# Two-layer attention and mixture-of-experts encoder: a tenth ring unit, two pick matrices with split gathers, narrow experts in layer 0, eight loads of the input weights

## The chip, the cores and the metric

The kernel runs on one core of a Trainium2 chip. Its engines work side by side and meet at semaphores: TensorE (PE in the rows, with PEld for its weight loads), VectorE (DVE), ScalarE (ACT), GpSimd (POOL) and SyncE (SP), which here issues nearly every DMA. The metric is the device time of one execution in microseconds. Before the change it is 797.21 us, the median of 3 runs (796.92 to 797.81).

## What is computed

All data are float32: 256 tokens of width 1024, two layers. The reference, cut to what matters:

```python
for l in range(DEPTH):                     # 2
    h = rms_norm(x, attn_norm[l])
    u = h @ w_in[l]                        # 1024 x 2080
    x = x + concat(mla(u), swa(u), diff(u)) @ w_out[l]
    h = rms_norm(x, ffn_norm[l])
    x = x + hier_moe(h, ...)               # 4 groups x 8 experts, F = 256
return rms_norm(x, final_norm)

def hier_moe(t):                           # best group, best 2 experts in it
    for g in range(N_GROUPS):
        a = einsum('td,edf->tef', t, w_gate[g]); u = einsum('td,edf->tef', t, w_up[g])
        y = y + einsum('tef,efd->td', silu(a) * u * comb[:, g, :, None], w_down[g])
```

Every expert has tokens, so all 32 experts' weights of both layers must be read: 201 MB of the 234.5 MB that the kernel moves. The kernel computes an expert only for the tokens routed to it. Evaluated on its own inputs, the reference's router gives the fullest expert of layer 0 31 tokens, and the fullest three of layer 1 43, 42 and 35.

## The kernel before

**The ring.** `ring` is SBUF for nine units of 2 MB (`NBUF`, `UNIT`). In the expert stage of a layer SP loads 48 units one after the other (`pass_loads`); `BUF` says which buffer each uses. The first load into a buffer waits for `freed_attn` (the attention stage no longer needs it), each later one for `freed`, counted up by TensorE as it consumes units. During attention the same SBUF holds the input weights `win`, `wup` (units 0 to 4), `rq`, `kpd` (5), `wout` (6, 7), and `hT`, `low`, `vsd` (8). Other scratch, `hA`, `qTs`, `kps`, `qTd`, is allocated apart. The last three units of a layer go to buffers 3 to 5, and then SP goes on with the next layer's input weights.

**The start of a layer.** TensorE turns x (`turn_h`), then runs `project_in` for six output blocks, k by k as the input weights land in five loads (`IN_PARTS`: one, one, two, two, two of the eight k; the 1.1 MB of constants are loaded behind the second). ScalarE and GpSimd make the RMS scales of the low-rank parts and ScalarE writes `low`; TensorE waits for it (`low_ready`), turns it (L581), runs `project_in(6)`, `project_in(7)`, the up-projections (L595, L602) and `project_in(8)`, `project_in(9)`. Attention maps, the output projection and the router follow.

**The expert stage.** Experts come in eight quads of four (`QUAD`), a quad being six units: four of gate and up weights, two of down weights. The tokens of a quad are picked into 128 slots by a 0/1 matrix `pick`: four bins of 32 slots (one per expert, narrow), or, where quads are in `WIDE` (0, 1, 7, that is iterations 1, 3 and 5), pairs of experts sharing 64 slots. A narrow quad's gate/up matmuls use 32 columns of the array each and run four at a time, a wide quad's 64 columns, two at a time. If a bin overflows, the whole layer runs another pass. One iteration of `for i in range(NIT)` on TensorE is:

1. turn `pick` (L806), so that ScalarE can keep `pickT`, and after that VectorE builds the next `pick` in the same place (L1304);
2. `prepare(q + 1, i + 1)`: weights of the slots (L543), then the gather of the next quad's tokens into banks 5 and 4 (L551, two halves of 16 instructions), taken out by VectorE (L1320);
3. `gate_up` (L769, 64 instructions), then silu on ScalarE (L954) and the product on VectorE (L1358);
4. turn the hidden rows (L821), copy them (L957), `project_down` (L783), and scatter-add to x in banks 0 to 3 (`scatter`, L794).

In iteration 0, step 2 stands behind step 3. Ahead of the loop stand the bin ranks (L747 to L751), `prepare` for quad 0 and, earlier, `ident @ x` (L741) into banks 0 to 3. Float32 matmuls appear as two instructions each, so 8 matmuls are "x16".

## Time and profile before

| | before |
|---|---|
| median of 3 runs | 797.21 us |
| the profiled execution | 798.6 us |
| its span, first to last instruction | 796.8 us |
| TensorE busy | 706.3 us (89%) |
| TensorE's granted clock, mean | 0.962 |
| VectorE, ScalarE, GpSimd busy | 216.1, 132.7, 38.2 us |
| DMA: moved, mean rate | 234.53 MB, 294 GB/s |

The page cuts the span into 40 slices of 19.9 us, with the busy share of each engine, TensorE's granted clock and the DMA rate in each. The expert stages are about 195 to 399 us and 584 to 788 us. The span is 1.8 us shorter than the execution it belongs to, and that execution is 1.4 us longer than the median. "Idle before" in a row is the time for which the engine stood still ahead of that work, with what released it.

### The profile page before, as it was taken

To read this page: it belongs to the slowest core of one execution; us is meant where nothing else is said; L and a number is where in the kernel's file an instruction comes from. 1 tells how busy PE (TensorE), PEld (TensorE's weight loads), DVE (VectorE), ACT (ScalarE), POOL (GpSimd) and SP (SyncE) were. 2 spreads that over 40 slices of the span, in tenths; PEclk is the share of its full clock that TensorE was granted. 3 is DMA by queue.
4 is the path that set the end of the run, shared out by engine and by line. 5 is a ranking of instruction groups with operands and counts; after the bars stand their busy time and mean duration, and the time that the engine had idled before them with its cause. 6 is when DMAs were issued, how large, how long until landed. Compare 5 with 4: busy or idle time off the path is not lost.

```text
span 796.8 us, 9500 instructions
## 1 busy us (share of the span) xinstructions
PE 706.3 (89%) x3636; PEld 381.3 (48%) x3636; DVE 216.1 (27%) x706; ACT 132.7 (17%) x378; POOL 38.2 (5%) x81
## 2 busy tenths in 40 slices
PE   6989789996999998998798997989799999989883
PEld 4555556455534434444255655554564344443441
DVE  2031576234211111121121227652521111111113
ACT  1022365001000010000012124630010100000001
POOL 1031000000000000000012200000000000000001
PEclk9999989897999999999999998989889999999998
DMA  9910750234999999999993019002759999999992
GB/s 372 429 59 1 293 234 1 105 143 188 419 429 426 426 428 427 427 429 426 428 425 134 0 67 431 32 12 95 317 204 430 427 428 426 427 429 427 428 427 114
DMA packets 17183, 234.53 MB, mean 294 GB/s; under 512 B 1904, under 2 KB 2032, under 8 KB 2672
## 3 DMA queue, kind: packets, MB, share of 16 engines
q1 hardware_dynamic: 16992, 233.83, 69.8%
q8 instruction: 29, 0.48, 0.2%
q14 instruction: 18, 0.15, 0.1%
q10 hardware_dynamic: 144, 0.07, 0.0%
HBM read 232.85 MB, written 1.05 MB: 294 GB/s over the span
## 4 chain that ended last, share of the span: by engine, by line
PE 75%; DVE 8%; DMA 7%; ACT 4%; issue 2%; POOLq 1%; DVEq 1%; SPq 0%; POOL 0%; ACTq 0%
PE banks L769 18%; PE banks L565 13%; PE banks L783 9%; PE banks L551 8%; PE banks L643 7%; PE banks L794 7%; DMA ring<-expert_units_dram 5%; PE banks L668 3%; DMA ring<-in_w_in_dram 2%; ACT hA L914 1%; PE banks L595 1%; PE banks L602 1%; PE banks L699 1%; PE banks L543 1%; DVE nmax L1157 1%
## 5 line engine op out<-in xcount | busy, mean ns | idle before, releaser
L769 PE MATMUL banks<-ring,shared 128*32 128x512 f32 (+1 forms) x1024 | 154.7, 594 | 1.0 <-DMA ring<-expert_units_dram 1.0
L565 PE MATMUL banks<-ring 128*128 128x384 f32 (+2 forms) x320 | 114.7, 519 | 1.9 <-DMA ring<-in_w_in_dram 1.9
L769 PEld LDWEIGHTS banks<-ring,shared 128*32 128x32 f32 (+1 forms) x1024 | 46.8, 120 | 96.6 <-issue 93.0
L565 PEld LDWEIGHTS banks<-ring 128*128 128x128 f32 x320 | 61.5, 194 | 52.2 <-issue 29.9
L783 PE MATMUL banks<-ring,shared 128*32 128x512 f32 (+1 forms) x512 | 79.3, 595 | 7.6 <-ACT shared L957 3.3
L551 PE MATMUL banks<-shared,x 128*128 128x128 f32 x576 | 73.9, 290 | 0.6 <-DVE slot_rs L1316 0.6
L551 PEld LDWEIGHTS banks<-shared,x 128*128 128x128 f32 x576 | 70.9, 204 | 0.8 <-DVE slot_rs L1316 0.8
L794 PE MATMUL banks<-shared 128*128 128x512 f32 x128 | 59.7, 607 | 3.0 <-DVE shared L1373 1.6
L643 PE MATMUL banks<-ring 128*128 128x512 f32 x128 | 61.3, 621 | 0.0
L1358 DVE SCALAR_TENSOR_TENSOR shared<-shared,cc,banks 128x256 f32<-128x256 f32 x22 | 10.6, 480 | 151.2 <-ACT shared L954 151.2
L783 PEld LDWEIGHTS banks<-ring,shared 128*32 128x32 f32 (+1 forms) x512 | 23.7, 120 | 52.1 <-issue 48.6
L954 ACT ACTIVATE shared<-banks,slot_rs 128x256 f32<-128x256 f32 x22 | 10.4, 474 | 206.7 <-PE banks L769 206.7
L794 PEld LDWEIGHTS banks<-shared 128*128 128x128 f32 x128 | 22.9, 189 | 40.2 <-issue 26.9
L1320 DVE TENSOR_TENSOR shared<-banks,cst 128x512 f32<-128x512 f32 x36 | 24.9, 691 | 51.9 <-PE banks L551 51.9
L643 PEld LDWEIGHTS banks<-ring 128*128 128x128 f32 x128 | 24.6, 202 | 24.2 <-issue 24.0
L1064 DVE SCALAR_TENSOR_TENSOR hA<-banks,rs,cst 128x256 f32<-128x256 f32 (+4 forms) x36 | 11.9, 396 | 74.1 <-ACT ring L870 58.8
L914 ACT ACTIVATE hA<-banks,nmax 128x256 f32<-128x256 f32 x56 | 26.0, 470 | 35.1 <-DVE nmax L1157 35.1
L1304 DVE TENSOR_TENSOR shared<-cst,key 128x128 f32<-128x128 f32 x36 | 8.9, 288 | 79.5 <-PE banks L806 79.4
L976 POOL TENSOR_SCALAR rs<-ssq 128x1 f32<-128x1 f32 x10 | 3.0, 296 | 513.7 <-ACT hA L850 471.5
L679 PE MATMUL banks<-cst,hA 128*128 128x128 f32 x128 | 21.4, 294 | 6.1 <-DVE hA L1180 4.9
L959 ACT COPY shared<-banks 128x512 f32<-128x512 f32 x16 | 9.4, 586 | 91.4 <-PE banks L783 91.4
L1157 DVE TENSOR_REDUCE nmax<-banks 128x2 f32<-128x512 f32 x28 | 19.3, 689 | 19.4 <-PE banks L668 19.3
(185 smaller groups left out, 604.1 us busy)
## 6 DMA issues: line engine op xcount, KB each, us to landing
ring<-expert_units_dram SPq DMA_DIRECT2D x96, 2048.0 KB, 18.0
ring<-in_w_in_dram SPq DMA_DIRECT2D x6, 2080.0 KB, 21.1
ring<-in_w_out_dram SPq DMA_DIRECT2D x4, 2048.0 KB, 32.9
ring<-in_w_in_dram SPq DMA_DIRECT2D x4, 1040.0 KB, 15.8
ring<-in_w_up_dram SPq DMA_DIRECT2D x2, 1632.0 KB, 26.3
cst<-const_dram SPq DMA_DIRECT2D x1, 1078.5 KB, 11.4
x<-in_x_dram SPq DMA_DIRECT2D x2, 512.0 KB, 4.0
out_dram<-ring SPq DMA_DIRECT2D x2, 512.0 KB, 2.6
```

What stands on the lines that cost most here:

```text
L551: mm = pe.matmul(ps[:, bank, (k - k0) * P:(k - k0 + 1) * P], x[:, tt, k * P:(k + 1) * P], pick[:, tt, :], start=(tt == 0), stop=(tt == TT ...
L565: mm = pe.matmul(ps[:, bank, 0:w], hT[:, k, tt * P:(tt + 1) * P], win[:, k, c0:c0 + w], start=(k == 0), stop=(k == KD - 1))
L643: mm = pe.matmul(ps[:, WOUT_BANKS[j], :], hT[:, k, j // 2 * P:(j // 2 + 1) * P], wout[:, k, j % 2 * 512:(j % 2 + 1) * 512], start=(k == 0) ...
L668: mm = pe.matmul(ps[:, t_ % 3, qt * T:(qt + 1) * T], q_of(qt), k_all, start=True, stop=True)
L679: t = pe.transpose(ps[:, 3 + n_ % 2, kt * T + qt * P:kt * T + (qt + 1) * P], prob[unit_buf(n_)][:, qt, kt * P:(kt + 1) * P], ident)
L769: mm = pe.matmul(ps[r0:r0 + w, gu_bank(i, j // 2), :].rearrange("p (w f) -> p w f", w=2), hTg[i % 2][:, k, r0:r0 + w], unit_gu(n)[:, k % 2 ...
L783: mm = pe.matmul(ps[r0:r0 + w, 4 + half, :], hidT[which][:, c, r0:r0 + w], unit_down(6 * i + 4 + half)[:, 2 * which + j, c, :], start=(whi ...
L794: mm = pe.matmul(ps[:, 2 * tt + half, :], pickT[:, tt * P:(tt + 1) * P], y_sb[:, half, :], start=False, stop=False, skip_group_check=True)
L914: i = act.activation(prob[t_ % 4][:, qt, :], src, ACT.Exp, bias=nmax[:, t_, qt:qt + 1], accum_out=psum_[:, t_, qt:qt + 1])
L1064: return dve.scalar_tensor_tensor(out=out_, in0=src, scalar=rs[:, tt:tt + 1], in1=cs, op0=ALU.mult, op1=ALU.mult)
L1157: i = dve.tensor_reduce(nmax[:, t_, :], v, AX, ALU.max, negate=True)
L1320: dve.tensor_tensor(hTg[i % 2][:, k0:k0 + 4, :], ps[:, bank, :].rearrange("p (k s) -> p k s", k=4), g[:, k0:k0 + 4].unsqueeze(2).broadcast ...
```

## The change

- **Ring.** `NBUF` is 10 and `BUF` is `n % 10` throughout. The tenth unit, `last`, holds `hA`'s scratch, `qTs`, `kps` and `qTd` during attention; its first expert load waits for the third `freed_attn`. The tiles that were apart are gone. Squares of x go to `shared`; GpSimd clears `kps` each layer.
- **Layer 0 is narrow throughout**: `WIDE = ((), (0, 1, 7))`, by layer; constants of the bins are kept per layer.
- **Two pick matrices and split gathers.** `pick` and `pickT` have two places each. `prepare` becomes `gather(q, n, part)` and `turn_pick(l, q, i)`; the latter turns `pick` and makes the slot weights, now in a bank of the gate/up pair (`pickT_bank`).
- **Buffer release.** Unit 3 of a quad is freed by the gather behind `gate_up`, unit 4 at the first matmul on unit 5, unit 5 by the first scatter.
- **Start of a layer.** Eight loads of one k each; the constants behind the last. `project_in(6)` stands ahead of the wait for `low`. GpSimd's first wait for the constants is gone; the lambda exponentials come later on ScalarE and VectorE.
- **Router.** `ident @ x` of the last quarter of x moves behind the rank matmuls.

The core of the diff:

```diff
-WIDE = (0, 1, 7)
+WIDE = ((), (0, 1, 7))
-NBUF = 9
+NBUF = 10
-BUF = [n % NBUF if n < 45 else n - 42 for n in range(NUNIT)]
+BUF = [n % NBUF for n in range(NUNIT)]
-IN_PARTS = ((0, 1), (1, 2), (2, 4), (4, 6), (6, 8))
+IN_PARTS = tuple((k, k + 1) for k in range(KD))
...
-                        sp.wait_ge(s["freed_attn"], 4 * l + (1, 1, 1, 1, 1, 2, 3, 3, 4)[BUF[n]])
+                        sp.wait_ge(s["freed_attn"], 4 * l + (1, 1, 1, 1, 1, 2, 3, 3, 4, 3)[BUF[n]])
...
-                    if l == 0 and n == 1:
+                    if l == 0 and n == KD - 1:
                         sp.dma_start(cst[:, N_HEAD:N_CONST], ...
...
+                project_in(6)
                 pe.wait_ge(s["low_ready"], 4 * l + 4)
...
-                project_in(6)
                 pe.wait_ge(s["rope_mul"], 12 * l + 1)
                 project_in(7)
...
+                    if tt == 0:
+                        start_from_x(0, 0)
+                        start_from_x(0, 1)
+                start_from_x(1, 0).then_inc(s["freed_attn"], 1)
                 pe.wait_ge(s["member_ready"], l + 1)
...
-                prepare(before * NIT + l, 0)
+                start_from_x(1, 1)
+                gather(before * NIT + l, 0, 0)
+                gather(before * NIT + l, 0, 1)
...
                     for i in range(NIT):
-                        pe.wait_ge(s["gath_sb"], 2 * q + 2)
-                        for tt in range(TT):
-                            t = pe.transpose(ps[:, 4, tt * P:(tt + 1) * P], pick[:, tt, :], ident)
-                        t.then_inc(s["pickT_ps"], 1)
-                        if i == 0:
-                            gate_up(i)
-                            pe.wait_ge(s["pickT_sb"], u + 1)
-                            prepare(q + 1, i + 1)
-                        else:
-                            pe.wait_ge(s["pickT_sb"], u + 1)
-                            prepare(q + 1, (i + 1) % NIT)
-                            gate_up(i)
+                        if i == 0:
+                            turn_pick(l, q, 0)
+                        pe.wait_ge(s["gath_sb"], 2 * q + 2)
+                        if wide(l, i):
+                            pe.wait_ge(s["pickT_sb"], u + 1)
+                            pe.wait_ge(s["comb_sb"], u + 1)
+                        gate_up(i)
+                        if i == 0:
+                            gather(q + 1, 1, 0)
+                        gather(q + 1, i + 1, 1).then_inc(s["freed"], 1)
...
                         if i < NIT - 1:
-                            scatter(u, 0)
-                        scatter(u, 1)
+                            pe.wait_ge(s["pickT_sb"], u + 1)
+                            scatter(u, i, 0)
+                            turn_pick(l, q + 1, i + 1)
+                        scatter(u, i, 1)
+                        if i < NIT - 1:
+                            gather(q + 2, i + 2, 0)
```

## Rows read from the trace of the kernel before

**Rows 1.** The page: the span, and the DMA's rate in 40 slices.
```profile
span 796.8 us, 9500 instructions
GB/s 372 429 59 1 293 234 1 105 143 188 419 429 426 426 428 427 427 429 426 428 425 134 0 67 431 32 12 95 317 204 430 427 428 426 427 429 427 428 427 114
```

**Rows 2.** Windows: length, busy time per engine, granted clock, DMA share, GB/s.
```profile
188.00:198.00 10.00, 9.22 (x63) 7.06 (x66) 2.11 (x7) 2.94 (x3) 0.00 (x0) 0.75 0.00 1
198.00:394.00 196.00, 179.85 (x1120) 81.71 (x1116) 29.66 (x86) 14.89 (x33) 0.00 (x0) 1.00 1.00 425
```

**Rows 3.** Chain of waits, end of layer 1's expert stage: start, length, what.
```profile
761.97 20.73 DMA ring<-expert_units_dram
```

**Rows 4.** Timeline: the first released expert loads of layer 0; the last down matmuls of both layers.
```profile
197.40 62.41 SPq L474 DMA_DIRECT2D ring<-expert_units_dram  x16
...
393.72 1.92 PE L783 MATMUL banks<-ring,shared 128*32 128x512 f32 x16
...
777.93 1.92 PE L783 MATMUL banks<-ring,shared 128*32 128x512 f32 x16 [1.48 <-DMA ring<-expert_units_dram]
...
782.74 1.92 PE L783 MATMUL banks<-ring,shared 128*32 128x512 f32 x16
```

**Rows 5.** Chain of waits, layer 1: gate/up of a narrow, a wide, a narrow quad.
```profile
640.88 7.05 PE banks L769 x64
...
662.43 13.91 PE banks L769 x64
...
693.58 7.05 PE banks L769 x64
```

**Rows 6.** Timeline of TensorE and VectorE inside layer 1's iterations 2 and 3.
```profile
649.08 0.44 PE L821 MATMUL banks<-cst,shared 128*128 128x128 f32 x2 [1.19 <-DVE shared L1358]
...
650.07 3.64 PE L783 MATMUL banks<-ring,shared 128*32 128x512 f32 x32 [0.55 <-ACT shared L957]
...
652.05 0.69 DVE L1373 COPY shared<-banks 128x512 f32<-128x512 f32 x1 [3.03 <-PE banks L783]
...
653.63 3.70 PE L794 MATMUL banks<-shared 128*128 128x512 f32 x8
...
658.14 0.61 PE L543 MATMUL banks<-comb,shared 128*128 128x5 f32 x4 [0.58 <-DVE shared L1304]
...
658.61 3.82 PE L551 MATMUL banks<-shared,x 128*128 128x128 f32 x32
```

**Rows 7.** Timeline of TensorE at the start of layer 0.
```profile
19.28 24.13 PE L565 MATMUL banks<-ring 128*128 128x512 f32 x72 [1.88 <-DMA ring<-in_w_in_dram]
```

**Rows 8.** Timeline around the wait for `low` in layer 0.
```profile
46.16 2.29 PE L581 MATMUL banks<-cst,ring 128*128 128x128 f32 x10 [2.75 <-ACT ring L870]
...
49.63 1.61 DVE L1121 TENSOR_TENSOR shared<-banks,cst 128x512 f32<-128x512 f32 x3
...
59.30 5.98 PE L595 MATMUL banks<-ring,shared 128*128 128x288 f32 x24
```

**Rows 9.** Windows, TensorE alone: length, busy, granted clock, DMA share, GB/s.
```profile
46.00:47.00 1.00, 0.84 (x5) 0.65 0.00 0
...
49.00:50.00 1.00, 1.00 (x4) 0.64 0.00 0
```

**Rows 10.** Timeline between the router and the expert stage of layer 0.
```profile
183.59 0.65 PE L747 MATMUL banks<-member,cst 128*128 128x38 f32 x2 [4.16 <-DVE member L1277]
...
187.05 1.02 PE L543 MATMUL banks<-comb,shared 128*128 128x5 f32 x4 [1.11 <-DVE shared L1304]
...
195.35 7.07 PE L769 MATMUL banks<-ring,shared 128*32 128x512 f32 x64
```

**Rows 11.** Windows, TensorE alone, as rows 9.
```profile
182.00:183.00 1.00, 0.00 (x0) 0.92 1.00 426
...
193.00:194.00 1.00, 1.00 (x10) 0.96 0.00 0
...
384.00:388.00 4.00, 2.29 (x18) 1.00 1.01 430
```

More of the change, by code:

```diff
@@ L38, with wide, bins, gu_bank @@
 PAIRS_LO = 8
-def bins(i):
+def wide(l, i):
+    return QUAD[i] in WIDE[l]
+def bins(l, i):
     e = QUAD[i]
-    if wide(i):
+    if wide(l, i):
         return (2 * e, 2, PAIR_SLOTS) if e < 2 else (4 + NE, 2, PAIR_SLOTS)
     return 4 + 4 * e, 4, ONE_SLOTS
-def wide(i):
-    return QUAD[i] in WIDE
-def gu_bank(i, which):
-    return 6 + (which if wide(i) else i % 2)
-def n_gu(i):
-    return sum(2 if wide(n) else 1 for n in range(i))
-GU_PASS = n_gu(NIT)
+def gu_bank(l, i, which):
+    return 6 + (which if wide(l, i) else i % 2)
+def pickT_bank(l, i):
+    return 6 if wide(l, i) else 7 - i % 2
 UNIT = 4096
-NBUF = 9
+NBUF = 10
 NUNIT = 6 * NIT
-BUF = [n % NBUF if n < 45 else n - 42 for n in range(NUNIT)]
+BUF = [n % NBUF for n in range(NUNIT)]
 ORDER = (0, 2, 1, 3)
@@ L206, in encoder_kernel @@
     x = sb("x", [P, TT, D])
-    hA = sb("hA", [P, TT, KD, P])
-    hAf = hA[:, :, :, :].rearrange("p t k j -> p (t k j)")
+    last = ring[:, 9 * UNIT:10 * UNIT]
+    hAf = last[:, 0:2048]
     rqf = ring[:, 5 * UNIT:5 * UNIT + 2048]
@@ L239, in encoder_kernel @@
     masked = [ms[:, :, :], low[:, :, 256:512]]
+    pick = [f.rearrange("p (t s) -> p t s", t=TT) for f in (shared[:, 1024:1280], msf[:, 0:256])]
+    pickT = [shared[:, 1280:1536], msf[:, 256:512]]
     tmpA = [hAf[:, 0:512], hAf[:, 1024:1536]]
@@ L739, in _ @@
                         mm.then_inc(s["logit_ps"], 1)
-                    for half in range(2):
-                        mm = pe.matmul(ps[:, 2 * tt + half, :], ident, x[:, tt, half * 512:(half + 1) * 512],
-                                       start=True, stop=False, skip_group_check=True)
-                        if tt == 1 and half == 0:
-                            mm.then_inc(s["freed_attn"], 1)
+                    if tt == 0:
+                        start_from_x(0, 0)
+                        start_from_x(0, 1)
+                start_from_x(1, 0).then_inc(s["freed_attn"], 1)
                 pe.wait_ge(s["member_ready"], l + 1)
@@ L1363, in _ @@
[L1363 to L1371 removed]
+                        if i == 0:
+                            build_pick(1, *bins(l, 1))
@@ new lines, in _ @@
+                        comb_out(u, i)
+                        if i + 2 <= NIT:
+                            build_pick(i + 2, *(bins(l, i + 2) if i + 2 < NIT else (NBIN, nb, slots)))
+                        dve.drain()
+                        if i > 0:
+                            gather_out(q + 1, i + 1, 0)
+                        for which in range(2 if wide(l, i) else 1):
+                            dve.wait_ge(s["silu"], 2 * u + (1 + which if wide(l, i) else 2))
+                            dve.scalar_tensor_tensor(out=hid[which], in0=sil[which], scalar=cc[:, i % 2, which:which + 1],
+                                                     in1=ps[:, gu_bank(l, i, which), F:2 * F], op0=ALU.mult,
+                                                     op1=ALU.mult).then_inc(s["hid"], 1 if wide(l, i) else 2)
```

214 lines of the change are left out of this document (107 added, 107 removed).

## Prediction

> **What bounds the kernel now.** I read the slices first. The DMA's rate in them [rows 1] shows two long plateaus at 426 to 430 GB/s, the expert stages with the next layer's input weights behind the first, and between them slices near zero. TensorE is busy in both kinds of slice, so its share of 89% doesn't decide. The windows do: for the 196 us from 198 to 394 the DMA runs at 425 GB/s with nothing left over, and for the 10 us ahead of that it stands still [rows 2]. The nine units are then full, and the tenth load is issued when TensorE has consumed the first unit, at 197.40 [rows 4], 2.05 us after its first gate/up matmul at 195.35 [rows 10]. From there 39 units come at 2.097 MB / 427 GB/s = 4.9 us each, 191.5 us, plus about 4.5 us of start, last landing and packets of the next load moved between: the last down matmul starts at 393.72, with unit 47 [rows 4]. The chain of waits says the same of layer 1: its last piece in the expert stage is a DMA of 20.73 us [rows 3]. So an expert stage ends at its first release plus 39 units, if TensorE keeps up. Everywhere else the chain runs through TensorE and its waits, and there every microsecond of TensorE counts.
>
> TensorE only just keeps up in layer 1. It waits 1.48 us for unit 46 (777.93), and unit 47 lets it go on at 782.74 [rows 4]; a narrow quad takes it 662.43 - 640.88 = 21.55 us, a wide one 693.58 - 662.43 = 31.15 us [rows 5], against 6 x 4.9 = 29.5 us of loading.
>
> **Eight input loads.** The wait of 1.88 us at 19.28 [rows 7] is for the third and fourth k, which come in one load of 2.1 MB behind 1.1 MB of constants. Without these ahead, the third k lands some 5 us sooner, at about 12 to 13 us, and TensorE needs 4 us for each k against 2.5 us of loading, so no later load is awaited. Saved: 1.9 us, 0 to 1.9. The constants now land at about 27 us (10.7 MB at the plateau's rate, and the start); the first who needs them on the path is VectorE's rotation behind `low`, past 45 us [rows 8], and the pieces that GpSimd (clearing 512 more columns) and ScalarE (one exponential, later) take over fit into waits of many microseconds. The second slice moved 429 GB/s with such loads queued [rows 1], so queued loads overlap.
> In the Trainium skill, "DMA: Bandwidth & Descriptors", section "Anatomy of one DMA", one load costs about 2 us fixed plus its bytes at 436 GB/s; taken one after the other, eight would by an estimate need 35 us instead of 21, which would eat this saving. The slice speaks against reading it so.
>
> **`project_in(6)` ahead of the wait for `low`.** TensorE idles 2.75 us before L581 [rows 8], and right after that gap its clock falls to the lower level, 1.2 GHz: 0.65 in the first microsecond, back at 0.64 in the fourth [rows 9], together 3.4 us at half rate, or 1.7 us lost. The moved projection takes about 5 us, `low` is ready by then, and the idle goes. What is late next? L595 wants all of `lowT` (L1121), which VectorE begins at 49.63 and ends by 51.3, and it starts at 59.30 [rows 8]; 4.4 us earlier it still has 3.5 us in hand. Saved per layer: 2.75 us surely, 4.45 us if the clock stays up; I take 4.3, since in the trace the fall follows the gap. Layer 1 repeats the pattern row for row. Both layers: 8.6 us (5.5 to 8.9).
>
> **From the router to the first gate/up.** TensorE waits 4.16 us for `member` [rows 10]. In that gap its clock falls (0.92 in the slice from 182), and it is up again only at 193 [rows 11]: 10 us at half rate, with a second wait of 1.11 us at 187.05 for the first `pick` [rows 10]. Moving two instructions of `ident @ x` behind the rank matmuls lengthens the first wait, which is free, and fills the second: two instructions of 512 columns take 2 x 0.46 us at full rate (8 in 3.70 us, rows 6), 1.8 us at half, a little more than the wait, but the slot weights (0.9 us) leave this place too. That is 0.3 us; `turn_pick` then covers VectorE's last copy of the gather, 0.2 to 0.5 us more. Without the pause the clock may return sooner, worth up to 1.7 us. Per layer 0.3 to 2.5, I take 1.5. Both: 3.0 us.
>
> **The tenth unit.** One more unit can be loaded before the stage. The DMA stood still for 10 us there [rows 2], so its 4.9 us fit, and 38 units remain behind the first release: 4.9 us per layer, 9.8 in both, if nothing else ends later. Buffers: with ten, load n waits for unit n - 10, and TensorE frees units of a quad earlier than before; SP's queue never lacks one, since the releases come at least 7 us ahead of the DMA's need. The next layer's input weights wait for units 40 to 44, consumed before unit 47 lands; `wout` waits for units 46 and 47 and has 34 us of other loads ahead of it.
> Does TensorE keep up? In layer 1 it needs 4.9 us more than the 1.48 it now idles. The new order takes from each narrow quad the waits of 1.19 us (gather half 1 now covers silu and product) and 0.58 us (`pick` is built ahead) [rows 6]; of a wide one at least the 0.58. From quad 1 on 4 x 1.77 + 3 x 0.58 = 8.8 us, so yes, with 5 us to spare. The instructions are the same, only elsewhere.
>
> **Layer 0 narrow.** Three quads become 31.15 - 21.55 = 9.6 us cheaper [rows 5], 29 us of TensorE. None of it shortens the stage, which the DMA ends: this edit I cost at nothing. It has a price: a quad now takes TensorE 21.55 - 1.8 = 19.8 us against 29.5 us of loading, so from about the fifth quad on TensorE is starved. A gate/up unit is 7.05 / 4 = 1.8 us of work every 4.9 us, a gap of 3.1 us. The gaps of 2.75 and 4.16 us were followed by a fall of the clock [rows 8 to 11]; 2.29 of 4 us busy, in shorter pieces, was not (384 to 388, rows 11).
>
> **The tail.** The gather's second half now stands between the last gate/up unit (45) and unit 46. At full clock: 1.8 + 1.9 (half of 3.82) + 0.44 + 0.55 [rows 6] = 4.7 us, just under one unit; then 1.9 of down, 0.7 of copy and 1.9 of scatter end at 9.4 us, and unit 47 lands at 9.8: nothing lost. With the clock down at unit 45 and up again after some 5 us of work, 2.5 us are lost, and the last matmuls start 1.8 us late. Layer 1, ahead by the same gaps at its end, has the same tail. Per layer 0 to 4 us lost (4: the clock is low through unit 46); I take 1.8, both 3.6 us.
> The Trainium skill, "TensorE: Matmul & The Clock Gate", section "HAM oscillation", says that bursts of matmuls shorter than the waits for DMA let the clock fall at every wait. By that rule the 1.8 us per layer are due, which is what I take from the gaps; without it the sum would be 3.6 us better.
>
> **The sum.** 1.9 + 8.6 + 3.0 + 9.8 - 3.6 = 19.7 us. The profiled execution is 798.6 us and would come to 778.9; it stands 1.4 us above the median of the runs, 797.2, which comes to **777.5 us**. The ends: 1.9 + 8.9 + 5.0 + 9.8 = 25.6 saved, 771.6 us; 0 + 5.5 + 0.6 + 9.8 - 8.0 = 7.9 saved, 789.3 us. In attention the clock also falls at moments that will shift, some 2 us either way.
>
> **Rivals.**
> (a) *The clock stays down while layer 0 is starved, slower than before.* If the low level, once entered, outlasts continuous work, a quad costs about 2 x 19 = 38 us against 29.5 us of loading; over the last four quads that is 34 us, and 797.2 - 19.7 + 34 = 811 us. It decides once the tails lose over 20 us in sum. Against it: at half rate TensorE has no gaps, and after 3 to 10 us of work without gaps the clock was back both times [rows 9, 11]. 4 in 100. The section named above describes kernels that fall at every wait and recover in between.
> (b) *The clock takes most of it.* Full tail losses in both layers, nothing of the 1.7 us regained in either place: about 787 us. 16 in 100.
> (c) *TensorE becomes layer 1's bound.* If the waits of rows 6 come back in another place (VectorE's longer list per quad: product, two copies, two picks), layer 1 gains 1.5 us of its 4.9: 781 us. For it: VectorE now puts the copy of gather half 1 between product and `hidT`. Against it: its busy time there is a few us per quad. 12 in 100.
> (d) *No tail loss, clock back early:* 772 us. 20 in 100.
> (e) *The change isn't what it says:* an overflow in layer 0 would run a second pass of 48 x 4.9 = 235 us, 1013 us. The fullest expert has 31 tokens of 32 slots, so under 1 in 100.
> The forecast holds 47 in 100.
>
> **Range and chances.** 771 to 787 us leaves out (a), (e) and the slow half of (b). A difference of 0.2%, 1.6 us, is about what a measurement here tells from none. All cases but (a) and (e) are faster: 0.94 faster, 0.02 the same, 0.04 slower.
>
> **What would show it.** Right: no idle before the first transposes of `low`, and L595 some 6.3 us earlier; three to four units loaded without pause until about 5 us before the first release; unit 47's matmul about 190 to 193 us after the stage's first gate/up in both layers (198.4 now); TensorE waiting for DMA by tens of us in layer 0 and by 3 to 8 us in layer 1, its clock below 1 in layer 0's last quads. Wrong: a DMA rate under 420 GB/s inside a stage (a starved ring), layer 1's last quad without a wait for DMA (c), or a half clock that lasts beyond ten microseconds of unbroken work (a).

## The result and the profile after

The changed kernel takes **771.01 us**, the median of 4 runs (769.94 to 771.67), beside 797.51 us of the kernel before on the same chip (796.92 to 799.21): a ratio of 0.9664, 95% interval 0.965 to 0.9677. It is 26.5 us faster, where 19.7 were forecast; the time lies under the 777.5 that were forecast, and by the ratio (0.9664 of 797.21, 770.4 us) just under the range's 771.0. The profiled execution is 771.12 us, its span 1.8 us less, as before.

From the page of the changed kernel: the span, the clock and the DMA's rate in 40 slices of 19.2 us.

```profile
span 769.3 us, 9455 instructions
...
PEclk9999999797999999899999999989799999999998
...
GB/s 372 431 91 1 376 171 1 109 162 322 430 428 426 427 429 426 428 426 427 424 429 155 1 125 420 3 52 58 368 323 428 427 428 426 427 428 428 426 428 109
```

The plateaus run at 424 to 431 GB/s as in [rows 1]: the DMA moves no faster, it starts each stage with one unit more done. The next view says how far TensorE now waits for it. Waits of TensorE in the changed kernel, first 186 to 382 us (layer 0's expert stage), then 562 to 758 us (layer 1's): total us, times, longest.

```profile
PE banks L784 <- DMA ring<-expert_units_dram: 20.1, 8, 3.0
PE banks L798 <- DMA ring<-expert_units_dram: 10.6, 6, 3.0
...
PE banks L784 <- DMA ring<-expert_units_dram: 4.2, 2, 3.0
...
PE banks L798 <- DMA ring<-expert_units_dram: 3.1, 2, 1.8
```

30.7 us in layer 0 and 7.3 us in layer 1: the bound is the DMA in both, as forecast ("tens of us" and "3 to 8 us"). Where the 27.5 us of span went is read from the starts of the same instructions in the two timelines:

| stretch | before, us | after, us | gain | forecast |
|---|---|---|---|---|
| start to first up-projection (L595 / L609) | 59.30 | 52.66 | 6.64 | 6.2 |
| layer 1, its project-in to the same | 47.71 | 43.07 | 4.6 | 4.3 |
| first scores to rank matmuls, layers 0 / 1 | 94.71 / 94.84 | 94.42 / 93.23 | 0.3 / 1.6 | 0 |
| rank matmuls to first gate/up, 0 / 1 | 11.76 / 11.75 | 9.89 / 9.91 | 1.87 / 1.84 | 1.5 / 1.5 |
| first gate/up to last down, 0 / 1 | 198.37 / 198.32 | 192.85 / 193.21 | 5.5 / 5.1 | 3.1 / 3.1 |

The gains add up to 27.5, the forecasts to 19.7. Of the 7.8 us of difference 4.4 lie in the expert stages, 1.9 in attention, 1.5 in the rest.

The start of layer 0 in the changed kernel, timeline of TensorE (start, length, what, instructions, and in brackets the idle time before it with what ended it):

```profile
16.58 29.99 PE L579 MATMUL banks<-ring 128*128 128x384 f32 x91
46.41 1.25 PE L596 MATMUL banks<-cst,ring 128*128 128x128 f32 x10
47.50 5.33 PE L579 MATMUL banks<-ring 128*128 128x384 f32 x16
```

Neither the 1.88 us of [rows 7] nor the 2.75 us of [rows 8] is left, and the ten transposes take 1.25 us, not 2.29, since the clock stays up. Between router and gate/up, the same view and then windows of TensorE alone (length, busy, granted clock, DMA share, GB/s):

```profile
176.66 0.65 PE L760 MATMUL banks<-member,cst 128*128 128x38 f32 x2 [5.03 <-DVE member L1290]
...
178.81 2.05 PE L566 MATMUL banks<-x,cst 128*128 128x512 f32 x2
180.66 5.03 PE L546 MATMUL banks<-shared,x 128*128 128x128 f32 x32
...
186.55 1.92 PE L784 MATMUL banks<-ring,shared 128*32 128x512 f32 x16 [0.24 <-DVE shared L1336]
```
```profile
176.00:182.00 6.00, 5.34 (x19) 0.50 1.01 430
182.00:184.00 2.00, 2.00 (x14) 0.66 0.95 410
184.00:186.00 2.00, 2.00 (x21) 1.00 0.68 291
```

The pause of 1.11 us of [rows 10] is filled, and the clock is at its upper level by 184 us, at most 7.3 us after the rank matmuls began; before it was 9.4 us after (193, rows 11). In the last window the DMA still moves 291 GB/s where it had stopped at [rows 2]: that is the tenth unit still landing.

**The tail**, changed kernel, timeline of TensorE, layer 0's units 44 to 47 (L784 is gate/up, L798 down), then layer 1's:

```profile
364.21 3.62 PE L784 MATMUL banks<-ring,shared 128*32 128x512 f32 x16 [2.96 <-DMA ring<-expert_units_dram]
369.60 1.92 PE L784 MATMUL banks<-ring,shared 128*32 128x512 f32 x16 [1.77 <-DMA ring<-expert_units_dram]
...
374.55 1.92 PE L798 MATMUL banks<-ring,shared 128*32 128x512 f32 x16 [0.82 <-DMA ring<-expert_units_dram]
...
379.40 1.92 PE L798 MATMUL banks<-ring,shared 128*32 128x512 f32 x16
...
739.69 3.62 PE L784 MATMUL banks<-ring,shared 128*32 128x512 f32 x16 [2.96 <-DMA ring<-expert_units_dram]
744.58 1.92 PE L784 MATMUL banks<-ring,shared 128*32 128x512 f32 x16 [1.28 <-DMA ring<-expert_units_dram]
...
750.50 1.93 PE L798 MATMUL banks<-ring,shared 128*32 128x512 f32 x16 [1.80 <-DMA ring<-expert_units_dram]
...
755.21 1.92 PE L798 MATMUL banks<-ring,shared 128*32 128x512 f32 x16
```

The clock falls, as forecast, in a wait of 3 us. But it is unit 44 that then takes 3.62 instead of 1.92 us, and what it takes longer comes off the next wait, 1.77 instead of some 3 us; unit 45 and all behind it run at the full clock. In layer 0 unit 45 starts at 369.60, unit 46 at 374.55, unit 47 at 379.40: 4.95 and 4.85 us apart, the pace of the loads.

### The profile page after: what moved, and what is told of

Its sections match the earlier page's. It is cut to its first block, busy times and chain, and to the rows that moved or that the text cites. A ratio compares the mean times of both kernels' runs of the same rounds, so it can differ in the third digit from the quotient of the medians.

```text
span 769.3 us, 9455 instructions
## 1 busy us (share of the span) xinstructions
PE 672.7 (87%) x3622; PEld 361.8 (47%) x3622; DVE 209.5 (27%) x687; ACT 130.9 (17%) x375; POOL 39.2 (5%) x83
## 4 chain that ended last, share of the span: by engine, by line
PE 65%; DMA 21%; DVE 8%; ACT 2%; issue 2%; DVEq 1%; POOLq 1%; SPq 0%; ACTq 0%
DMA ring<-expert_units_dram 21%; PE banks L579 15%; PE banks L784 12%; PE banks L657 8%; PE banks L798 7%; PE banks L546 6%; PE banks L811 6%; PE banks L682 3%; PE banks L609 2%; PE banks L616 1%; PE banks L713 1%; PE banks L536 1%; PE banks L720 1%; ACT ring L926 1%; PE banks L566 1%
## 5 line engine op out<-in xcount | busy, mean ns | idle before, releaser
L784 PE MATMUL banks<-ring,shared 128*32 128x512 f32 (+1 forms) x1024 | 143.5, 624 | 24.8 <-DMA ring<-expert_units_dram 24.4
L784 PEld LDWEIGHTS banks<-ring,shared 128*32 128x32 f32 (+1 forms) x1024 | 38.7, 117 | 116.1 <-issue 74.7
L798 PE MATMUL banks<-ring,shared 128*32 128x512 f32 (+1 forms) x512 | 71.3, 607 | 21.3 <-DMA ring<-expert_units_dram 13.6
L798 PEld LDWEIGHTS banks<-ring,shared 128*32 128x32 f32 (+1 forms) x512 | 19.4, 115 | 61.6 <-issue 37.1
L546 PEld LDWEIGHTS banks<-shared,x 128*128 128x128 f32 x320 | 40.7, 203 | 13.0 <-issue 11.5
L546 PE MATMUL banks<-shared,x 128*128 128x128 f32 x320 | 42.1, 289 | 0.0
L546 PEld LDWEIGHTS banks<-ms,x 128*128 128x128 f32 x256 | 30.6, 194 | 10.4 <-issue 10.4
L811 PE MATMUL banks<-shared,ms 128*128 128x512 f32 x64 | 31.4, 613 | 3.2 <-DVE shared L1389 1.8
L546 PE MATMUL banks<-ms,x 128*128 128x128 f32 x256 | 32.2, 281 | 0.0
L926 ACT ACTIVATE ring<-banks,nmax 128x256 f32<-128x256 f32 x56 | 26.0, 470 | 35.1 <-DVE nmax L1170 35.1
L811 PE MATMUL banks<-shared 128*128 128x512 f32 x64 | 30.9, 606 | 0.0
L682 PE MATMUL banks<-ring 128*128 128x256 f32 x112 | 30.7, 397 | 0.0
L693 PE MATMUL banks<-cst,ring 128*128 128x128 f32 x128 | 20.4, 284 | 6.0 <-DVE ring L1193 4.9
## 6 DMA issues: line engine op xcount, KB each, us to landing
ring<-in_w_up_dram SPq DMA_DIRECT2D x2, 1632.0 KB, 29.8
```

The costliest lines, as they stand in the source:

```text
L546: mm = pe.matmul(ps[:, bank, (k - k0) * P:(k - k0 + 1) * P], x[:, tt, k * P:(k + 1) * P], pick[n % 2][:, tt, :], start=(tt == 0), stop=(tt ...
L682: mm = pe.matmul(ps[:, t_ % 3, qt * T:(qt + 1) * T], q_of(qt), k_all, start=True, stop=True)
L693: t = pe.transpose(ps[:, 3 + n_ % 2, kt * T + qt * P:kt * T + (qt + 1) * P], prob[unit_buf(n_)][:, qt, kt * P:(kt + 1) * P], ident)
L784: mm = pe.matmul(ps[r0:r0 + w, gu_bank(l, i, j // 2), :].rearrange("p (w f) -> p w f", w=2), hTg[i % 2][:, k, r0:r0 + w], unit_gu(n)[:, k ...
L798: mm = pe.matmul(ps[r0:r0 + w, 4 + half, :], hidT[which][:, c, r0:r0 + w], unit_down(6 * i + 4 + half)[:, 2 * which + j, c, :], start=(whi ...
L811: mm = pe.matmul(ps[:, 2 * tt + half, :], pickT[i % 2][:, tt * P:(tt + 1) * P], y_sb[:, half, :], start=False, stop=False, skip_group_chec ...
```

## The experiments

All are the changed kernel with one edit, except where the kernel before is named. "Before" ran beside each.

**The tenth unit taken away** from the changed kernel:
```diff
-BUF = [n % NBUF for n in range(NUNIT)]
+BUF = [n % 9 if n < 45 else n - 42 for n in range(NUNIT)]
```


> The changed kernel with the buffer order of before: nine units carry expert loads, the tenth is attention scratch only; all else as changed (771.0 us). Theory (the DMA ends each expert stage; the tenth unit is worth one load per stage): +4.9 us per layer, 780.8 us, the last down matmuls 198 us behind the first gate/up matmul in both layers. Rival (the new order of TensorE's work is what shortened the stages): under +3 us in all, 774 us.


Measured: 783.18 us (782.45 to 784.23), ratio 0.9817 [0.9797, 0.9837]. That is 2.4 us above the 780.8 expected. The unit is worth 12.2 us by the medians, and 5.5 and 5.2 us by the stages, which come out at 198.40 in both layers; one unit's load is 4.9. The other 1.5 us by the medians lie outside the stages, where the code is the same. Layer 1's tail of this kernel, timeline of TensorE, shows the case that I had forecast, the clock down at unit 45:

```profile
755.47 3.44 PE L784 MATMUL banks<-ring,shared 128*32 128x512 f32 x16 [2.85 <-DMA ring<-expert_units_dram]
758.84 2.19 PE L546 MATMUL banks<-shared,x 128*128 128x128 f32 x16
...
761.81 1.92 PE L798 MATMUL banks<-ring,shared 128*32 128x512 f32 x16 [0.57 <-DVE shared L1336]
...
766.52 1.92 PE L798 MATMUL banks<-ring,shared 128*32 128x512 f32 x16
```

From unit 45 to unit 47 this takes 766.52 - 755.47 = 11.05 us, in layer 0 of the same kernel (unit 45 at 374.55, at full rate; unit 47 at 384.37) 9.82. So the clock at unit 45 costs 1.2 us where it happens, and no wait for the DMA is left at unit 46. These 1.2 us are in the 5.2 of layer 1: of those, 4.0 are left for the buffer itself.

**The tenth unit, and nothing else, put into the kernel before** (ring of ten, with the attention scratch in its last unit), **and the same with layer 0 narrow:**
```diff
-NBUF = 9
+NBUF = 10
...
-BUF = [n % NBUF if n < 45 else n - 42 for n in range(NUNIT)]
+BUF = [n % NBUF for n in range(NUNIT)]
```


> The kernel before with the tenth unit alone (scratch moved into it, ten buffers in turn); old order of TensorE's work, layer 0 wide as before. Theory (TensorE in the old order has only the 1.5 to 2.5 us in hand that it idled at the end of a stage): 797.5 minus 1.5 to 2.5 us per layer, 793 to 794.5 us, with TensorE no longer waiting for unit 46. Rival (the tenth unit alone gives its load): 797.5 - 9.8 = 787.7 us.

> The kernel before with the tenth unit and layer 0 narrow; old order of TensorE's work. Theory: layer 0's stage shortens by the whole unit, 4.9 us, since narrow quads leave TensorE 29 us in hand; layer 1's by 1.5 to 2.5 us: 790 to 791.5 us. Rival (the clock falls in the waits of a starved layer 0 and the tail loses 1.8 us or more): 792 to 794 us.


Measured: 793.88 us (793.38 to 794.8), ratio 0.9944 [0.9925, 0.9964], and 801.29 us (798.13 to 803.17, 10 runs), 1.003 [1.0013, 1.0047]. The first is as expected in time: the stages shorten by 2.3 and 1.1 us only (1.5 to 2.5 each were expected), because TensorE becomes the bound. In the last quad of layer 1 nothing waits for a DMA any more; timeline of TensorE, kernel before with ten units:

```profile
646.35 0.44 PE L821 MATMUL banks<-cst,shared 128*128 128x128 f32 x2 [1.19 <-DVE shared L1358]
647.34 3.64 PE L783 MATMUL banks<-ring,shared 128*32 128x512 f32 x32 [0.55 <-ACT shared L957]
...
774.28 1.92 PE L783 MATMUL banks<-ring,shared 128*32 128x512 f32 x16 [0.55 <-ACT shared L957]
```

So the unit needs the new order of gather and `pick` to be worth its 4.9 us a layer: by the ratios it brings 0.0056 x 798 = 4.5 us without that order and 12.2 with it, by the stages alone 3.4 and 10.7. The second kernel missed by 10 us, and only layer 1, whose experts are as wide as before, had got longer: its stage is 205.74 us instead of 197.23. Layer 0's is 195.41 us, 3.0 us shorter than before where 4.9 were expected; in its last quad the clock was down at units 45 and 46, which took 3.44 and 2.86 us instead of 1.92. Timeline of TensorE in it, then the window over the down matmuls:

```profile
645.99 0.44 PE L817 MATMUL banks<-cst,shared 128*128 128x128 f32 x2 [1.31 <-DVE shared L1352]
646.98 5.34 PE L780 MATMUL banks<-ring,shared 128*32 128x512 f32 x32 [0.55 <-ACT shared L952]
652.25 3.70 PE L791 MATMUL banks<-shared 128*128 128x512 f32 x8
```
```profile
646.00:650.00 4.00, 3.45 (x18) 1.20 (x22) 0.00 (x0) 0.37 (x1) 0.00 (x0) 0.63 0.98 418
```

The down matmuls of a narrow quad take 5.34 us instead of 3.64 at a granted clock of 0.63, behind waits of 1.31 and 0.55 us with 0.44 us of work between. Layer 1's narrow quads of this kernel at 646.98, 701.50 and 756.02 all begin so, 54.5 us apart. The wait is 0.12 us longer than in the kernel above (1.19), where the clock stays up. Whether these 0.12 us make the difference, or the moment at which the wait comes, the runs don't show: in layer 0 of this kernel the same wait is 1.23 us, and behind it the down matmuls took 5.34 us in one quad (from 274.68) and 3.64 us in the one before it (from 253.09). To test the pause itself, it was filled with one idle matmul:
```diff
+                        if i > 0 and not wide(l, i):
+                            pe.wait_ge(s["gath_sb"], 2 * q + 4)
+                            fill(4, 1)
```


> The kernel before with the tenth unit and narrow layer 0, and one idle matmul of 512 columns behind each narrow quad's gate/up matmuls, in the wait of 1.2 us for silu and product. Theory (in that kernel the clock falls in this wait in each narrow quad of layer 1 and half of its down matmuls run at half rate, 1.7 us four times): down matmuls of narrow quads back at 3.64 us from 5.34, layer 1's stage 197 to 198 us from 205.7, 791 to 793 us in all. Rival (something else in that kernel lowers the clock): near 800 us still.


Measured: 789.83 us (789.36 to 791.24), ratio 0.9888 [0.985, 0.9925]; layer 1's stage is back at 197.85 us and layer 0's at 192.78. Timeline of TensorE:

```profile
640.90 0.44 PE L825 MATMUL banks<-cst,shared 128*128 128x128 f32 x2 [0.26 <-DVE shared L1360]
641.89 3.64 PE L785 MATMUL banks<-ring,shared 128*32 128x512 f32 x32 [0.55 <-ACT shared L960]
```

A matmul for nothing makes the kernel 11.5 us faster: it was the pause that brought the clock down. Of the 11.5 us, 7.9 are layer 1's stage and 2.6 layer 0's. The 7.9 us are three times 1.7 us and 2.8 us more in the last quad, where units 46 and 47 are 779.38 to 786.88 us in the chain, 7.5 us apart, and 4.7 us in the filled kernel. (In this and the other filled kernels an idle matmul multiplies `ident` by x into a bank that is overwritten before anyone reads it.)

**The tail.** Three edits: in the last quad the gather's second half ahead of `gate_up`, so that it no longer stands between units 45 and 46; and eight or two idle matmuls between unit 45 and the gather.
```diff
+                        if i == NIT - 1:
+                            gather(q + 1, i + 1, 1)
```
```diff
+                        if i == NIT - 1:
+                            pe.wait_ge(s["pick_ready"], q + 2)
+                            fill(4, 8)
```
(two in the last one: `fill(4, 2)`)


> The changed kernel with the second half of the last quad's gather ahead of its gate/up matmuls instead of behind them, which takes 1.9 us out of the tail in both layers. Theory (the tail at full clock is just under the time to the last landing): the same within 1 us, 770 to 772 us. Prediction's reading: the 1.8 us lost in each tail come back, 767 to 768 us.

> The changed kernel with eight matmuls of 512 columns that nobody needs, 1.8 us at the full clock, between unit 45 and the gather's second half in the last quad of each layer. The prediction had this tail full to 0.4 us and then over by 1.8 us a layer. If TensorE's work between units 45 and 47 sets the end of a stage, each stage comes out 1.8 us longer and the run 3 to 4 us: 774 to 775 us. If the DMA sets it with the waits for unit 46 left over (0.82 us in layer 0, 1.80 us in layer 1), those take the added work in: the waits vanish, stages grow by at most 1 us and 0 us, 771 to 772 us.

> As the kernel with work added in the tail, but with two idle matmuls, 1.8 us by what they took there (0.89 us each), instead of eight. If the slack of the tail is the wait for unit 46 (0.82 us in layer 0, 1.80 in layer 1), the stages grow by 1.0 and 0 us and the run by 1 us: 772 us. If the tail has no slack, both grow by 1.8: 774.6 us.


Measured: 772.47 us (772.22 to 772.92), 782.92 (781.56 to 784.84) and 771.37 (770.92 to 772.53); ratios 0.9682 [0.9666, 0.9699], 0.9817 [0.9783, 0.9852], 0.9676 [0.9656, 0.9697]. The first gains nothing, and its stages, 193.41 and 193.63 us, are 0.6 and 0.4 longer. It is not a clean test of the tail, since the clock fell in a new place: with the gather gone, unit 46 came behind waits of about 1.24 and 1.33 us and took 3.18 us in layer 0 (row below) and 3.56 in layer 1, so that unit 47 started 5.95 and 6.32 us after it. The second fell outside both expectations, since an idle float32 matmul of 512 columns is two instructions and eight of them took 7.13 us, not 1.8. Timelines of TensorE, layer 0, of the kernel with the gather first, of that with eight idle matmuls and of that with two:

```profile
374.50 3.18 PE L798 MATMUL banks<-ring,shared 128*32 128x512 f32 x16 [1.33 <-DMA ring<-expert_units_dram]
```
```profile
370.52 7.13 PE L556 MATMUL banks<-x,cst 128*128 128x512 f32 x16
...
380.23 1.92 PE L803 MATMUL banks<-ring,shared 128*32 128x512 f32 x16 [0.57 <-DVE shared L1344]
```
```profile
370.83 1.98 PE L556 MATMUL banks<-x,cst 128*128 128x512 f32 x4
...
375.38 1.92 PE L803 MATMUL banks<-ring,shared 128*32 128x512 f32 x16 [0.56 <-DVE shared L1344]
```

With 7.13 us added the stages are 199.02 and 198.96 us, 6.2 and 5.8 longer, so 1.0 and 1.4 us of it were absorbed: the end has a slack of about 1 us, and what exceeds it lengthens the stage. With 1.98 us added they are 193.63 and 193.53, 0.8 and 0.3 longer; that agrees, but stages with no edit differ as much (192.14 to 193.21 in the changed kernel's two traces). The wait that stays at unit 46, 0.56 us, is for the copy behind the transposes of the hidden rows; the DMA's part of the 0.82 us in the changed kernel is thus 0.26, and 1.24 of the 1.80.

**Layer 0 wide again, and layer 0 narrow with its gaps partly filled:**
```diff
-WIDE = ((), (0, 1, 7))
+WIDE = ((0, 1, 7), (0, 1, 7))
```
```diff
+                            if k in (4, 6) and l == 0 and i >= 3:
+                                fill(4, 2)
```


> The changed kernel with quads 0, 1 and 7 wide in layer 0 too. Theory (the DMA ends the stage, and with the new order TensorE keeps up even with three wide quads, as it does in layer 1): the same within 1 us, 770 to 772 us, layer 0's stage 193 us. Rival (narrow experts are what lets TensorE keep up in layer 0): slower by 3 to 5 us, 774 to 776 us.

> The changed kernel with idle matmuls in TensorE's waits for DMA in layer 0, quads 3 to 7 (two of 512 columns ahead of the third and fourth gate/up unit and of the last down unit). The clock should stay at 1.0 in layer 0's stage (0.94 to 0.95 from 262 us on as it is). Theory (the changed kernel's tail loses nothing to the clock, since it is back up at unit 45): the same within 1 us, 770 to 772 us. The prediction's reading (1.8 us lost per tail): 769 us, layer 0's stage 191 us.


Measured: 772.35 us (771.36 to 772.92), ratio 0.9674 [0.9654, 0.9694], and 773.65 (769.71 to 774.5), 0.9702 [0.9686, 0.9718]. The first can't be told from the changed kernel. The second can: its interval lies above the changed kernel's [0.965, 0.9677], and by the ratios it is 3 us slower, where 770 to 772 us were expected. Its trace is of the fastest of its five runs, 769.71 us; the other four took 772.76 to 774.5, and where they lost it no trace shows. The stages below are therefore those of the traced run. Layer 0's stage is 192.38 us wide, 192.85 narrow, 192.41 narrow and filled. Windows of TensorE alone from 262 to 378 us, of the changed kernel and then of the filled one:

```profile
262.00:378.00 116.00, 85.88 (x577) 0.93 1.00 427
```
```profile
262.00:378.00 116.00, 103.14 (x628) 1.00 1.01 427
```

In these two traces the clock that layer 0 loses, 0.93 instead of 1.00, costs at most 0.4 us of the stage: the DMA moves 427 GB/s either way.

**The start of a layer:** `project_in(6)` back behind the wait for `low`; the old five loads with the constants early.
```diff
-                project_in(6)
                 pe.wait_ge(s["low_ready"], 4 * l + 4)
...
+                project_in(6)
                 pe.wait_ge(s["rope_mul"], 12 * l + 1)
```
```diff
-IN_PARTS = tuple((k, k + 1) for k in range(KD))
+IN_PARTS = ((0, 1), (1, 2), (2, 4), (4, 6), (6, 8))
...
-                    if l == 0 and n == KD - 1:
+                    if l == 0 and n == 1:
```


> The changed kernel with project_in(6) back behind the wait for low and its transposes. Theory (the wait of 2.75 us and the half clock that follows it stand on TensorE's path, 4.4 to 4.7 us per layer): 779.5 to 780.5 us. Rival (only the idle itself counts, the clock falls somewhere else instead): 776.5 us.

> The changed kernel with layer 0's input weights in the five loads of before and the constants early among them. The step of the prediction says 1.9 us are lost again (the wait of 1.88 us before the third k returns): 772.9 us. If small loads cost or gain nothing here, or the gain is taken back by the wait for the constants, 771 us.


Measured: 779.24 us (778.51 to 780.23), ratio 0.9753 [0.9716, 0.979], and 772.08 (771.11 to 774.28), 0.9687 [0.9654, 0.972]. The first is 8.2 us over the changed kernel by the medians and 7.1 by the ratios, where the forecast had 8.6. In the traces the first scores come 4.67 us later in layer 0, where the transposes behind the wait run at the lower clock (2.40 us, the first row below), but only 2.97 us later in layer 1, counted from unit 47: there the same wait of 2.75 us came back and the clock stayed up behind it (the ten transposes took 1.31 us). So the kept clock was worth 1.7 to 1.9 us in one layer and nothing in the other. With five loads the first scores begin 1.98 us later (84.22 instead of 82.24); attention happened to be shorter by 0.6 us in layer 0, and the median is 1.1 us up, which the intervals can't tell from nothing. The rows, timelines of TensorE in the two kernels:

```profile
44.43 2.40 PE L595 MATMUL banks<-cst,ring 128*128 128x128 f32 x10 [2.74 <-ACT ring L879]
```
```profile
19.26 21.12 PE L579 MATMUL banks<-ring 128*128 128x512 f32 x63 [1.57 <-DMA ring<-in_w_in_dram]
```

**Between router and gate/up:** the second half of `ident @ x` back ahead of the rank matmuls, and five idle matmuls ahead of them.
```diff
+                start_from_x(1, 1)
                 pe.wait_ge(s["member_ready"], l + 1)
...
-                start_from_x(1, 1)
```
```diff
+                fill(7, 5)
                 pe.wait_ge(s["member_ready"], l + 1)
```


> The changed kernel with the second half of ident @ x back ahead of the rank matmuls, where it fills the wait for member. From the traces: TensorE's work after that wait falls by two instructions of 1.03 us at half clock, but the first pick is then awaited (1.11 us in the trace of before). If only the sum of work counts, 0.9 us less per layer, 769 us; if the clock in the gather falls at the new pause, as with the idle matmuls in that wait, nothing or a loss: 771 to 773 us.

> The changed kernel with five idle matmuls of 512 columns (results overwritten) in TensorE's wait of 5.0 us for the router's result, in both layers. Theory (this wait is what lowers the clock, and 9 us of rank matmuls, ident @ x and gather at half rate stand on the path to the first gate/up matmul, hence to the first released load): from the first rank matmul to the first gate/up 7.0 to 7.5 us instead of 9.9, 5 us less in all, 766 us. Rival (the clock falls anyway, from the small matmuls that follow): no change, or up to 1 us slower where the fillers end late.


Measured: 775.07 us (773.41 to 775.44), 0.9708 [0.9676, 0.9741], and 770.09 (769.44 to 774.73), 0.9667 [0.963, 0.9703]. The first lies above both of its expectations. It has the stretch at 10.81 and 10.97 us, 0.9 and 1.1 longer, and its stages are longer too, 193.76 and 193.84 us. The tails show why: here the clock is down at unit 45 in both layers, the case that I had forecast. Timeline of TensorE, layer 0, units 45 to 47:

```profile
369.72 3.51 PE L784 MATMUL banks<-ring,shared 128*32 128x512 f32 x16 [3.22 <-DMA ring<-expert_units_dram]
...
376.00 1.93 PE L798 MATMUL banks<-ring,shared 128*32 128x512 f32 x16 [0.56 <-DVE shared L1336]
...
380.71 1.92 PE L798 MATMUL banks<-ring,shared 128*32 128x512 f32 x16
```

From unit 45 to unit 47 it is 10.99 us, in layer 1 11.07 (unit 45 took 3.59 us there), against 9.80 in layer 0 of the changed kernel: 1.2 and 1.3 us lost. What puts the fall at unit 45 here is open; unit 44 of layer 1 took 1.92 us behind a wait of 2.97.

The second cuts the stretch only to 9.71 and 9.23. Its timeline of TensorE, layer 0:

```profile
170.85 4.45 PE L567 MATMUL banks<-x,cst 128*128 128x512 f32 x10
176.04 0.41 PE L766 MATMUL banks<-member,cst 128*128 128x38 f32 x2 [0.73 <-DVE member L1296]
...
179.46 5.43 PE L546 MATMUL banks<-shared,x 128*128 128x128 f32 x32 [1.18 <-DVE shared L1323]
```

The rank matmuls now run at the full clock (0.41 us instead of 0.65), but TensorE is done with them early, stands 1.18 us for VectorE's `pick`, and its clock falls there: the gather takes 5.43 us. So VectorE's chain, and no longer TensorE's rate, holds this stretch once the rank matmuls are fast.

**Attention.** Idle matmuls in its short waits, with five before the rank matmuls (`fill` of one or two at three places); the projection of the second head group spread over the gaps between maps; the whole of `ident @ x` behind attention; and the last two together.
```diff
+                    if t_ >= NMAPS - 1:
+                        pe.wait_ge(s["prob_ready"], NMAPS * l + NMAPS - 2)
+                        fill(2, 1)
```
```diff
+                    if NMAPS - 1 <= t_ < NMAPS + 4:
+                        project(1, t_ - NMAPS + 1)
...
-                for k in range(NPLAIN // 2):
-                    project(1, k)
+                project(1, NPLAIN // 2 - 1)
```
```diff
-                    if tt == 0:
-                        start_from_x(0, 0)
-                        start_from_x(0, 1)
...
+                start_from_x(0, 0)
+                start_from_x(0, 1)
```


> As the run with fillers ahead of the router's result, and besides two idle matmuls ahead of the fourth map's transposes (a wait of 2.4 us) and one each in the four waits behind the last maps. Theory (the half rate behind these waits, 3 us and some 10 us per layer, is on TensorE's path): 1.5 us and 3 to 5 us less per layer, 756 to 760 us. Rival (fillers take the engine when real work is due, and VectorE or ScalarE are what the maps wait for): within 2 us of the run without these.

> The changed kernel with five of the six first steps of the output projection's second block moved ahead, one each into TensorE's waits behind the last five maps (its bank 2 instead of 4). Theory (work of 4.3 us per layer moves into waits of about 4 us, and the clock stays up over them, another 2 to 4 us): 6 to 8 us less per layer, 756 to 760 us. Rival (ScalarE's and VectorE's chain of the last maps is delayed by what now stands ahead of it on TensorE): 2 to 3 us less per layer, 765 to 767 us.

> The changed kernel with ident @ x of the first 128 tokens moved from ahead of the second half's transposes into the wait for the router's result. Theory (1.7 us of TensorE's work leave the path to the router, and fill 1.7 us of its wait of 5 us): 1.7 us less per layer, more where the clock then stays up: 766 to 768 us. Rival (the second half's transposes wait for VectorE's add anyway): within 1 us of 771.

> The changed kernel with both orders together: the second head group's projection in attention's gaps, and the whole of ident @ x behind the attention. Either alone gave 770.1 and 770.35 us, within a microsecond of the changed kernel. If what they save is work under the path they add up to 769 to 770 us; if each only moves the moments of the clock, the pair may land anywhere from 767 to 772 us.


Measured: 769.27 us (766.41 to 770.08), 0.9645 [0.9629, 0.9662]; 770.08 (769.41 to 770.98), 0.9636 [0.9599, 0.9672]; 770.35 (770.11 to 771.44), 0.9644 [0.9608, 0.968]; 768.72 (765.63 to 771.23, 6 runs), 0.9645 [0.9617, 0.9673]. None can be told from the changed kernel with certainty. The 756 to 760 us that I hoped for of two of them were far off, and so were the 766 to 768 of the third. Where the projection's 7.6 us went, timeline of TensorE, with the projection early:

```profile
143.00 0.66 PE L733 MATMUL banks<-cst,ring 128*128 128x128 f32 x4 [4.00 <-DVE ring L1227]
143.50 15.60 PE L657 MATMUL banks<-ring 128*128 128x512 f32 x32
```

In the changed kernel this piece of projection stood before L730, at 137.90 with 7.61 us, and covered VectorE's norm of the heads. Moved ahead, it leaves a wait of 4.00 us, and behind it the clock is down: 15.60 us for the same 32 instructions that took 13.90.

**The changed kernel again**, for its own moments.


> The changed kernel again, nothing edited, for a second look at its own moments. If the 1.9 us that it gained beyond the forecast in attention belong to the order of its work, score to rank matmuls takes 94.4 us in layer 0 and 93.2 us in layer 1 again, and the median is within 0.5 us of 771.0. If they are moments of the clock that shift from run to run, these two figures lie elsewhere by a microsecond or more, while the expert stages stay at 192.9 and 193.2 us within 0.3.


Measured: 770.24 us (769.72 to 771.36), 0.9664 [0.9644, 0.9684]. Scores to rank matmuls take 94.86 and 93.16 us (94.42 and 93.23 before), the stages 192.65 and 192.14. Over ten traces with the changed kernel's work between first scores and rank matmuls unedited (its own, its repetition's, and those of kernels that edit other places) this stretch goes from 93.0 to 94.9 us in layer 0 and from 92.4 to 94.7 in layer 1. It is longer where the clock is down for longer: the mean granted clock is 0.91 over the 94.42 and 94.86 us of layer 0 in the two traces, 0.93 over the 93.23 and 93.16 of layer 1, and 0.94 over the 92.38 of the kernel with two idle matmuls in the tail.

## Why the forecast was too slow

**The bound: right.** A stage ends at its first release plus the loads left. Undone alone, the tenth unit costs 5.5 and 5.2 us a stage against 4.9 forecast (1.2 of the 5.2 is the clock at unit 45), and TensorE keeps up only with the new order; the narrow quad is 19.45 us long in layer 1 (613.25 to 632.70 in the chain), 19.8 by the forecast's working, the wide one 29.8. These rows of the chain of waits, changed kernel, answer to [rows 5]:

```profile
613.25 7.00 PE banks L784 x64
...
632.70 13.89 PE banks L784 x64
...
662.47 7.00 PE banks L784 x64
...
713.85 36.57 DMA ring<-expert_units_dram
```

**Eight loads and `project_in(6)`: right in mechanism and size.** 6.64 us of 6.2 in layer 0 and 4.6 of 4.3 in layer 1; both waits return when the edits are undone. The kept clock is part of it, as taken, but the undone kernel shows that this part is no certain one: behind the same wait the clock fell in layer 0 and not in layer 1. The Trainium skill, "DMA: Bandwidth & Descriptors", section "Anatomy of one DMA", read as one load after the other, would have eaten the first step (the section's figures are of loads that GpSimd issues, and SyncE issues these); the first slice moved 372 GB/s and the second 431, as with the old loads (372 and 429, rows 1), and no wait for input weights is left, so the loads overlap.

**Router to gate/up: right, a little low.** 1.87 and 1.84 us of 1.5 each; undone, 0.9 to 1.1 of it comes back. The clock was up at most 7.3 us after the rank matmuls rather than 9.4, which is the part that I had called possible.

**The tail: the step that failed.** I took 1.8 us lost per layer, 3.6 in all, "with the clock down at unit 45". In the two profiled executions of the changed kernel, four tails, it was down at unit 44 each time. The 1.5 to 1.7 us that this unit took longer came off the next gap, and unit 45 came after a wait of only 1.28 to 1.77 us and at the full clock. Two things were wrong in the step. The place: I let the fall come at unit 45, though the same gaps stand before every unit of the last quads. Unit 45 is not safe either: in the traces of five of the other kernels it was down there in one layer or both. The size: where it fell at unit 45 alone (nine units, layer 1; `ident @ x` first, both layers), it cost 1.2 to 1.3 us, not 1.8, since the clock was back sooner than the 5 us of work that I had allowed: with nine units unit 45 took 3.44 us instead of 1.92, but the gather behind it 2.19 against 2.05 in the changed kernel. That the changed kernel has its falls at unit 44 is thus measured and not explained, and so far luck. The missing loss accounts for 3.6 of the 4.4 us that the stages gained beyond the forecast; the other 0.8 us is two stages of 192.1 to 193.2 us against 193.5.
The Trainium skill, "TensorE: Matmul & The Clock Gate", section "HAM oscillation", has the clock fall at every wait when bursts are shorter than the waits. The trace agrees in part: after waits of 2.96 us the unit took 3.62, after 1.77 and 1.28 us 1.92; but after the 2.97 us named above it took 1.92 too, so not every such wait does it. And the loss that I hung on it was not there, since a unit at half the clock still fits between two loads as long as it isn't unit 45, which has the gather behind it: layer 0 at 0.93 ends at most 0.4 us later than at 1.00.

**Layer 0 narrow at nothing: right.** Wide again the stage is 0.5 us shorter, inside what can be told; rival (a) is gone, for in layer 0's stage the low clock never lasted beyond one or two units.

**Attention: 1.9 us that no step had.** The forecast allowed 2 us either way. The repetition gave the same 1.6 to 1.7 us in layer 1, but kernels that differ elsewhere spread over 2 us per layer with this code the same. With the code unedited it is longer where the clock is down for longer. That doesn't explain the gain over the kernel before, which took 94.84 us in layer 1 at a mean granted clock of 0.92: where the 1.6 us went stays open.

Of the rivals, (d), no tail loss and the clock back early, came true: 772 us forecast at a chance of 20 in 100, 771.0 measured. That the number fits so well is in part luck, as 1.9 us of the gain are attention's, which (d) didn't hold. (b) and (c) are refuted by the stages and by layer 1's 7.3 us of waits for the DMA. Case (c), though, is what the tenth unit alone does.

## What to carry to other kernels

A buffer more shortens a stage bound by loads only as far as the compute engine has idle time; measure that idle first, and make it where it lacks (4.5 us without the reordering, 12.2 with it; by the stages alone 3.4 and 10.7). Price a fall of the clock by whether the work at half the clock still fits before the next load: if it does, it costs next to nothing, and if it doesn't, it costs only the overhang (1.2 us here). Ask it of each unit, as the one with other work behind it has the least room. A short pause in a compute-bound loop is another matter, and filling it, even with a useless matmul, can pay (11.5 us here); but filling the pause ahead of a chain on another engine only moves the pause.

## What the runs showed that I had not expected

A pause of 1.31 us, where one of 1.19 us left it up, put the clock down behind it, three times in a row at the same place of a loop, 54.5 us apart; one matmul in it brought 7.9 us of that stage back. Second, an idle float32 matmul of 512 columns took 0.89 us at the full clock, as two instructions, so fillers must be costed in instructions. Third, one kernel's runs spread from 765.63 to 771.23 us (both attention edits), where the changed kernel's eight lie within 2.0 us. The fastest had the highest mean granted clock, 0.964, and the slowest the lowest, 0.951; in which stretch they differ no trace shows, as only the fastest has one.
